# Expert blocks in six places instead of seven

### What is the reference?

```python
def hier_moe(h, w_gr, b_gr, w_er, b_er, w_gate, w_up, w_down):
    t = h.reshape(-1, D_MODEL)
    ...
    combine = jnp.einsum('tk,tke->te', w, sel)      # two experts of one group for each token
    hg = jnp.einsum('td,edf->tef', t, w_gate)       # w_gate, w_up: 16 x 1024 x 512
    hu = jnp.einsum('td,edf->tef', t, w_up)
    act = jax.nn.silu(hg) * hu * combine[:, :, None].astype(t.dtype)
    return jnp.einsum('tef,efd->td', act, w_down).reshape(h.shape)   # w_down: 16 x 512 x 1024

def reference(...):
    for l in range(DEPTH):
        mp = adaln(c_ctx[None, :], ada_w[l], ada_b[l])
        ms = adaln(c, ada_w[l], ada_b[l])
        ...                                          # norm, modulation, mixer of layer l
        hp = hp + mp[:, 2][:, None, :] * op
        hs = hs + ms[:, 2][:, None, :] * os_
        hp = hp + mp[:, 5][:, None, :] * hier_moe(...)
        hs = hs + ms[:, 5][:, None, :] * hier_moe(...)
```

### Which lines change?

Expert blocks may lie in the ring and in the arena only. The seventh place stays declared, and is used by the path for tokens that exceed an expert's capacity; the table assigns no block to it any more.

```diff
             may = list(range(RING))
             if n == 0 or expert:
                 may += [RING, RING + 1]
-            if expert and not w.startswith(f"D{LAST}"):
-                may += [RING + 2]
```

### What did one profiled run look like?

How to read it: one execution, slowest core, us unless ns; L and a number is a source line. 1 busy time by engine, 2 the same in 40 slices (tenths; PEclk the granted TensorE clock), 3 DMA queues, 4 the chain that set the end, 5 groups by cost and what they waited for, 6 DMA issues and landing times.

```text
span 1826.2 us, 20719 instructions
## 1 busy us (share of the span) xinstructions
PE 1719.6 (94%) x8682; PEld 899.1 (49%) x8682; DVE 519.1 (28%) x1146; ACT 364.8 (20%) x703; POOL 104.8 (6%) x155
## 2 busy tenths in 40 slices
PE   5989999999998999989999999998999999899995
PEld 2444343367545444334864543435786654534441
DVE  1131221220442122230022212214334982312123
ACT  2031010121222111021201210103222661201111
POOL 1000000000000000000000000000001950000000
PEclk8999999999799999999999999999999999899998
DMA  9999999999349999998645999998864576599992
GB/s 388 355 420 427 426 427 427 401 350 345 116 163 407 426 428 426 427 367 333 222 184 196 400 428 426 427 425 329 305 242 158 136 245 235 209 429 425 427 427 116
DMA packets 92849, 614.07 MB, mean 336 GB/s; under 512 B 7505, under 2 KB 7729, under 8 KB 51409
## 3 DMA queue, kind: packets, MB, share of 16 engines
q1 hardware_dynamic: 85584, 585.36, 79.1%
q0 software_dynamic: 7168, 27.33, 4.7%
HBM read 608.34 MB, written 4.33 MB: 335 GB/s over the span
## 4 chain that ended last, share of the span: by engine, by line
PE 76%; DMA 12%; DVE 6%; ACT 3%; issue 3%; POOL 0%; SPq 0%; DVEq 0%; POOLq 0%; ACTq 0%
PE psum L1072 19%; PE psum L595 14%; PE psum L1107 12%; PE psum L588 12%; PE psum L1054 5%; DMA ring<-in_moe_w_down 5%; PE psum L1124 4%; PE psum L654 3%; DMA ring<-in_ada_w 3%; DMA arena<-in_moe_w_down 2%; DMA acc<-in_moe_w_down 1%; DVE arena L1796 1%; ACT arena L1407 1%; PE psum L1092 1%; PE psum L692 1%
## 5 line engine op out<-in xcount | busy, mean ns | idle before, releaser
L1072 PE MATMUL psum<-ring,arena 128*64 128x512 f32 x1152 | 342.9, 594 | 0.0
L588 PE MATMUL psum<-at,ring 128*128 128x256 f32 x1024 | 223.6, 380 | 0.0
L588 PEld LDWEIGHTS psum<-at,ring 128*128 128x128 f32 x1024 | 193.7, 190 | 28.4 <-issue 1.6
L1072 PE MATMUL psum<-arena 128*64 128x512 f32 x608 | 190.0, 594 | 0.0
L1107 PE MATMUL psum<-ring,arena 128*64 128x512 f32 x624 | 185.0, 599 | 5.0 <-DMA ring<-in_moe_w_down 2.9
L1072 PEld LDWEIGHTS psum<-ring,arena 128*64 128x64 f32 x1152 | 107.9, 137 | 165.3 <-issue 165.3
L1868 DVE TENSOR_TENSOR outtmp<-psum,gate 128x512 f32<-128x512 f32 x128 | 87.7, 685 | 333.9 <-PE psum L1124 333.9
L595 PE MATMUL psum<-ring,at 128*128 128x512 f32 (+1 forms) x416 | 172.5, 569 | 0.4 <-DVE at L1711 0.4
L1859 DVE TENSOR_TENSOR arena<-arena,psum 128x512 f32<-128x512 f32 x32 | 33.7, 1055 | 364.9 <-PE psum L1072 364.9
L1054 PE MATMUL psum<-arena,xn 128*128 128x128 f32 x1024 | 126.1, 284 | 6.4 <-issue 6.4
L1054 PEld LDWEIGHTS psum<-arena,xn 128*128 128x128 f32 x1024 | 122.7, 200 | 7.5 <-issue 7.5
(11 more groups left out here) (258 smaller groups left out, 1526.8 us busy)
## 6 DMA issues: line engine op xcount, KB each, us to landing
ring<-in_ada_w SPq DMA_DIRECT2D x43, 2048.0 KB, 11.1
ring<-in_moe_w_down SPq DMA_DIRECT2D x39, 2048.0 KB, 20.0
ring<-in_moe_w_up SPq DMA_DIRECT2D x38, 2048.0 KB, 15.2
ring<-in_moe_w_gate SPq DMA_DIRECT2D x34, 2048.0 KB, 17.7
arena<-in_moe_w_gate SPq DMA_DIRECT2D x22, 2048.0 KB, 13.4
arena<-in_moe_w_down SPq DMA_DIRECT2D x17, 2048.0 KB, 16.7
arena<-in_moe_w_up SPq DMA_DIRECT2D x16, 2048.0 KB, 18.5
ring<-in_ssd_w_in SPq DMA_DIRECT2D x12, 2048.0 KB, 9.5
```

What stands on the lines that cost most here:

```text
L588: last = nc.tensor.matmul(dst, slot(k)[:, c, m * P:(m + 1) * P], src[:, c, :], start=(c == 0), stop=(c == nk - 1))
L1072: last = nc.tensor.matmul(ps[b][e * CAP:(e + 1) * CAP, :], rows, slot_half(k + e, 4, h)[:, c, :], start=(h == 0 and c == 0), stop=(h == 1 ...
```

### What were the times without the change?

| what | value |
|---|---|
| time, median of three runs | 1832.34 us |
| the profiled execution: time, span | 1827.94 us, 1826.2 us |
| TensorE matmuls busy | 1719.6 us, 94% of the span |
| VectorE, ScalarE, GpSimd busy | 519.1, 364.8, 104.8 us |
| moved by DMA | 614.07 MB, mean 336 GB/s |
| chain that ended last | TensorE 76%, DMA 12%, VectorE 6% |
| loads into the seventh place | 26, each as two of 1,024 KB |

### What was predicted before the run?

The prediction took expert weight transfers, almost level with TensorE, to bound the kernel. Layer 0 nothing, layers 1 and 2 1.5 to 2 us each and layer 3 about 4.5 us sum to about 8 us: 1840 us, range 1833 to 1848.

### Did it help?

The edit cost 0.55% of the run time.

With six places the kernel takes 1840.39 us (median of 4 runs, 1838.91 to 1843.22) against 1831.68 us for the kernel before beside it: 1.0055 times as long, interval 1.0042 to 1.0067.

What follows compares the result with a forecast made beforehand.

Steps and rivals of the forecast that it cites:

- What bounds the stage: Expert weight streaming: transfers at 427 GB/s take 29.5 us a pair, TensorE 28.57; layers 1 to 3 live on their starting lead.
- The layers: Expert stages: layer 0 loses nothing, layers 1 and 2 lose 1.5 to 2 us each, layer 3 about 4.5 us.
- slack: Layers 1 and 2 show no wait for a transfer, so some slack is left; loss estimated at 1.5 to 2 us each.
- "nothing": Layer 0, bound by transfers and with a backlog of some 9 us at its start, should cost nothing.
- Where the lead is lost: Start of layers 1 to 3: one block of lead is lost; in layer 3 later blocks land up to 4.9 us later.
- early enough in steady state: Later pairs: a load's place is free about 22 us before it is needed, with other blocks queued, so six places suffice.
- The sum: Layers 1 to 3 together: about 4.5 us in layer 3 plus 1.5 to 2 us each in layers 1 and 2, about 8 us.
- The way to the other side: Layer 0's ring places free earlier for layer 1's loads, slack covers the rest: 1831 us; faster 0.06, within 0.2% 0.26.

### Why was the prediction right, and which step of it was not?

The forecast was 1840 us, slower, for a loss of one block of lead in layers 1 to 3; 1840.39 us were measured, 1.0055 times the kernel before (1831.68 us). Lead means how far the queue of weight transfers runs ahead of TensorE.

The main cause: six places of 2 MB hold too little lead for a stage in which a pair of experts needs 29.36 us of transfers and 28.57 us of TensorE. The 0.8 us lost per pair reach TensorE from about the fourth pair on; seven places hold one block more, which lasts to the end but for 0.5 us in layer 3. With the seventh place open in the first five pairs of a layer alone the kernel took 1830.24 us against 1830.74 before; with six places and 0.5 MB less to move in six pairs of layers 1 to 3 it took 1828.38 us.

- **What bounds the stage.** It was said that transfers and TensorE run almost level, 29.4 or 29.5 against 28.57 us a pair, and that layers 1 to 3 live on their lead. Right: after the change the pairs of layer 1 are 28.57 us apart up to 686.67 and 29.36 us from 716.38 on, at 427 to 428 GB/s in both kernels.
- **The layers.** Nothing was forecast for layer 0, 1.5 to 2 us each for layers 1 and 2, and about 4.5 us for layer 3, 8 us in all. Measured in the profiled executions: 2.92, 2.84 and 4.62 us for layers 1 to 3, 10.4 in all. Layers 1 and 2 had less slack left than estimated, about 2 of the 4.9 us of a block and not about 3: they had shown no wait before, which says that slack was not below zero, but not how much there was. In layer 0 the last down product started 0.07 us earlier in this execution, but 1.6 to 2.3 us later than before in three other runs with six places there, so that "nothing" is not confirmed. That the time came within 0.4 us of the forecast is partly luck: the medians differ by 8.7 us, and the kernel before ran 0.66 us faster beside this one than when the forecast was made.
- **Where the lead is lost: the step that failed.** The text put the loss at the start of the layer ("What is lost is one block of lead at the start") and held six places for early enough in steady state. The first half is what the kernel after shows: counted from 40 us ahead of layer 1's first gate product, it had moved 2.08 MB less than the kernel before 18 us into the stage, and hardly anything was lost or won later (1.90 MB after 150 us). The second half failed. With that block given back and six places from then on, the kernel took 1837.41 us against 1831.12: it started layer 1's stage 2.06 MB ahead of the kernel with six places throughout, and 94 us later 0.36 MB were left, since the queue twice ran dry waiting for places, once down to 109 GB/s for 1.5 us. With six places and a block less to move it took 1838.18 us, and the queue idled for nearly all that it was spared. So six places also limit how far ahead the queue can be later on. The sum did not suffer, because the lead at the start and the lead that can be held differ by the same block, 4.9 us; that is luck as far as this step goes.
- **Not later either.** With the seventh place opened only from the fourth pair on the kernel took 1843.21 us: the queue was busy all the time by then (427 GB/s), and a free place gave it nothing to do sooner. In these runs a place was worth something while the queue would otherwise have been idle, and it paid out pairs later.
- **The way to the other side.** It was said that layer 1's first loads might go out sooner, for 1831 us. One did: the first block of layer 1's projection weights was issued at 352.09 instead of 364.20. Layer 1's first gate product began at 567.88 against 568.15, 0.27 us sooner.

### What carries over to other kernels?

Where loads and products run almost level, judge a buffer's depth by two things: how much lead it can hold, which shows in how close the queue comes to running dry in each cycle, and how much the slower side loses per cycle times the cycles in the stage. Here 0.8 us times eight pairs had to be covered; six places covered about four pairs, seven all eight but for 0.5 us in the last layer. A wait late in a stage can be the bill for idle transfers early in it. So a place added only where the wait stands gave nothing here (1843.21 us), nor did a block saved where the queue then idled (1838.18 us), while a quarter of one block less in each of six pairs of layers 1 to 3 did the work of the seventh place (1828.38 us).

### What did the runs show of the hardware?

One queue, fed with 2 MB blocks from HBM, kept 427 to 428 GB/s for 140 us at a stretch in both kernels. The Trainium skill, page "DMA: Bandwidth & Descriptors", section "Where 436 GB/s comes from", gives about 435 GB/s for the fabric's ports and says that for transfers between HBM and SBUF the HBM side binds, at about 358, which it has as a stack's 716 divided by two cores. Here one core ran the step; the measurement is near the first number and above the second, and the measurement decides.

In layer 3 of the kernel after, the last pair takes longer than the transfers of expert blocks explain: 1763.22 to 1793.85 is 30.63 us, where the pairs from 1674.66 up to 1733.38 took 29.35 to 29.37 us. (The pair between took 29.84 us; those 0.5 us stay unexplained.)

```profile
1733.38 7.10 PE psum L1105 x32
...
1763.22 7.10 PE psum L1105 x32
...
1793.85 7.10 PE psum L1105 x32
```

In that stretch another queue, GpSimd's, brings the weights of the final norm (0.52 MB; an estimate from the rate is 1.2 us at 427 GB/s). From the transfers of the kernel after, 1763 to 1794:

```profile
DMA packets 1015, 13.22 MB, mean 427 GB/s; under 512 B 112, under 2 KB 112, under 8 KB 240
...
q1 hardware_dynamic: 870, 12.68, 96.2%
q0 software_dynamic: 144, 0.52, 4.2%
...
arena<-in_final_g POOLq DMA_DIRECT2D x1, 512.0 KB, 11.5
```

29.36 and 1.2 make 30.6. The same page of the Trainium skill, "DMA: Bandwidth & Descriptors", section "Issuing engines are not separate DMA queues", states that transfers issued by different engines run on the same 16 DMA engines and interleave; this stretch agrees, with 427 GB/s for both queues together. No run moved that load elsewhere, so the cause of the 1.2 us is argued and not shown.
